# Loading x by token tiles, and the next tile's norm behind a tile's gates

### What does this kernel compute?

```python
def rmsnorm(x, w):
    xf = x.astype(jnp.float32)
    xf = xf * lax.rsqrt(jnp.mean(xf * xf, axis=-1, keepdims=True) + EPS)
    return (xf * w.astype(jnp.float32)).astype(x.dtype)

def swiglu(h, w_gate, w_up, w_down):
    return (jax.nn.silu(h @ w_gate) * (h @ w_up)) @ w_down

...
            x = x + 0.5 * swiglu(rmsnorm(x, ffn1_norm[i]), ffn1_w_gate[i], ffn1_w_up[i], ffn1_w_down[i])
            m, s5r, s5i, ssd1, conv1 = mixer(rmsnorm(x, mix_norm[i]), *st, *mix_params)
            x = x + m.astype(x.dtype)
            x = x + 0.5 * swiglu(rmsnorm(x, ffn2_norm[i]), ffn2_w_gate[i], ffn2_w_up[i], ffn2_w_down[i])
...
```

### Which lines change?

x is loaded as five transfers, one for a token tile, in place of eight. For the first group of the first feed-forward the gate and up weights come as three column pieces of 256, in turn with x: piece 1 is issued once x tile 0 has landed, piece 2 once tile 1 has; x tile 1 is issued once piece 0 has landed, tile 2 once piece 1 has. In both feed-forwards only tile 0's norm stands ahead of the first gates; within group 0 the norm of tile tt + 1 stands behind the gates and ups of tile tt, on all three engines, and ahead of tile tt's down products (TensorE) and their additions (VectorE).

```diff
--- before.py
+++ after.py
@@ -247,7 +247,7 @@
         N = 5 * w + tt
         for c in range(8):
             if w == 0:
-                act.wait_ge(sem("xload%d" % c), 16)
+                act.wait_ge(sem("xload%d" % tt), 16)
             if w in (1, 3):
                 act.wait_ge(sem("xadd"), ((w - 1) // 2 * 20 + 15 + tt) * 8 + c + 1)
             if N > 0:
@@ -308,7 +308,15 @@
         Wd = wd_d[f].rearrange("(fc p) d -> p fc d", p=128)
         if gi >= 2:
             pool.wait_ge(sem("down"), 8 * (20 * f + 5 * (gi - 1)))
-        for kc in (0, 4):
+        if L == 0:
+
+            for k in range(3):
+                if k:
+                    pool.wait_ge(sem("xload%d" % (k - 1)), 16)
+                cs = slice(256 * k, 256 * k + 256)
+                pool.dma_start(out=wg_s[0][:, :, cs], in_=Wg[:, :, cs]).then_inc(sem("wfirst%d" % k), 16)
+                pool.dma_start(out=wu_s[0][:, :, cs], in_=Wu[:, :, cs]).then_inc(sem("wfirst%d" % k), 16)
+        for kc in (0, 4) if L else ():
             pool.dma_start(out=wg_s[b][:, kc:kc + 4, :G * 128], in_=Wg[:, kc:kc + 4, c0 * 128:(c0 + G) * 128]).then_inc(sem("wg%d_%d" % (b, kc)), 16)
             pool.dma_start(out=wu_s[b][:, kc:kc + 4, :G * 128], in_=Wu[:, kc:kc + 4, c0 * 128:(c0 + G) * 128]).then_inc(sem("wu%d_%d" % (b, kc)), 16)
         pool.dma_start(out=wd_s[b][:, :G, :], in_=Wd[:, c0:c0 + G, :]).then_inc(sem("wd%d" % b), 16)
@@ -322,10 +330,13 @@
         for gi, (c0, G) in enumerate(GROUPS):
             b = gi % 2
             use = 16 * (2 * f + gi // 2 + 1)
+            usew = use if b else use - 16
             for tt, (t0, w) in enumerate(TT):
                 T = f * 20 + gi * 5 + tt
                 ab = T % 2
                 if gi == 0:
+                    if tt == 0:
+                        norm_pe(2 * f, 0, n)
                     pe.wait_ge(sem("nout"), 8 * (10 * f + tt + 1))
                 n0 = n
                 for fc in range(G):
@@ -334,21 +345,25 @@
                         pe.wait_ge(sem("sgd"), n - 1)
                     if gi == 3 and fc == 0 and tt:
                         pe.wait_ge(sem("nstd"), 10 * f + 5 + tt)
-                    if gi == 0 and fc == 0 and tt == 0:
-                        pe.wait_ge(sem("nstd"), 10 * f + 5)
+                    if gi == 0 and fc == 0:
+                        pe.wait_ge(sem("nstd"), 10 * f + tt + 1)
+                    if f == 0 and gi == 0 and tt == 0 and fc % 2 == 0:
+                        pe.wait_ge(sem("wfirst%d" % (fc // 2)), 32)
                     for kc in range(8):
-                        if tt == 0 and fc == 0 and kc % 4 == 0:
-                            pe.wait_ge(sem("wg%d_%d" % (b, kc)), use)
+                        if tt == 0 and fc == 0 and kc % 4 == 0 and (f or gi):
+                            pe.wait_ge(sem("wg%d_%d" % (b, kc)), usew)
                         mm = pe.matmul(pg[:, :w], wg_s[b][:, kc, fc * 128:(fc + 1) * 128], h[:, kc, t0:t0 + w], start=(kc == 0), stop=(kc == 7))
                     mm.then_inc(sem("gate"), 1)
                     if n >= 2:
                         pe.wait_ge(sem("prod"), n - 1)
                     for kc in range(8):
-                        if tt == 0 and fc == 0 and kc % 4 == 0:
-                            pe.wait_ge(sem("wu%d_%d" % (b, kc)), use)
+                        if tt == 0 and fc == 0 and kc % 4 == 0 and (f or gi):
+                            pe.wait_ge(sem("wu%d_%d" % (b, kc)), usew)
                         mm = pe.matmul(pu[:, :w], wu_s[b][:, kc, fc * 128:(fc + 1) * 128], h[:, kc, t0:t0 + w], start=(kc == 0), stop=(kc == 7))
                     mm.then_inc(sem("up"), 1)
                     n += 1
+                if gi == 0 and tt < 4:
+                    norm_pe(2 * f, tt + 1, n)
                 if tt == 0:
                     pe.wait_ge(sem("wd%d" % b), use)
                 for dc in range(8):
@@ -374,6 +389,8 @@
                         act.wait_ge(sem("prod"), n - 1)
                     act.activation(out=sg[n % 2][:, :w], in_=ps[n % 2][:, :w], func=AF.Silu).then_inc(sem("sgd"), 1)
                     n += 1
+                if gi == 0 and tt < 4:
+                    norm_act(2 * f, tt + 1)
                 if gi == 3:
                     norm_act(after, tt)
 
@@ -389,6 +406,8 @@
                     dve.wait_ge(sem("sgd"), n + 1)
                     dve.tensor_tensor(out=actb[T % 2][:, fc, :w], in0=ps[2 + n % 2][:, :w], in1=sg[n % 2][:, :w], op=ALU.mult).then_inc(sem("prod"), 1)
                     n += 1
+                if gi == 0 and tt < 4:
+                    norm_dve(2 * f, tt + 1)
                 for dc in range(8):
                     k = 8 * T + dc
                     dve.wait_ge(sem("down"), k + 1)
@@ -1397,8 +1416,6 @@
 
     def tensor_program():
         pe.wait_ge(sem("k0"), 2)
-        for tt in range(5):
-            norm_pe(0, tt, 0)
         ffn_pe(0, 1)
         phase_end(pe)
         phase_wait(pe, 1)
@@ -1411,14 +1428,11 @@
         s5_pe()
         phase_end(pe)
         phase_wait(pe, 4)
-        for tt in range(5):
-            norm_pe(2, tt, 0)
         ffn_pe(1, 3)
 
     def scalar_program():
         act.wait_ge(sem("k0"), 2)
-        for tt in range(5):
-            norm_act(0, tt)
+        norm_act(0, 0)
         ffn_act(0, 1)
         phase_end(act)
         phase_wait(act, 1)
@@ -1432,14 +1446,12 @@
         s5_act()
         phase_end(act)
         phase_wait(act, 4)
-        for tt in range(5):
-            norm_act(2, tt)
+        norm_act(2, 0)
         ffn_act(1, 3)
 
     def vector_program():
         dve.wait_ge(sem("c_normw"), 16)
-        for tt in range(5):
-            norm_dve(0, tt)
+        norm_dve(0, 0)
         ffn_dve(0, 1)
         phase_end(dve)
         phase_wait(dve, 1)
@@ -1452,8 +1464,7 @@
         s5_dve()
         phase_end(dve)
         phase_wait(dve, 4)
-        for tt in range(5):
-            norm_dve(2, tt)
+        norm_dve(2, 0)
         ffn_dve(1, 3)
 
     def gpsimd_program():
@@ -1475,8 +1486,10 @@
 
     def sync_program():
         sp.dma_start(out=normw, in_=normw_d).then_inc(sem("c_normw"), 16)
-        for c in range(8):
-            sp.dma_start(out=x[:, c, :], in_=xT_v[:, c, :]).then_inc(sem("xload%d" % c), 16)
+        for tt, (t0, n) in enumerate(TT):
+            if tt in (1, 2):
+                sp.wait_ge(sem("wfirst%d" % (tt - 1)), 32)
+            sp.dma_start(out=x[:, :, t0:t0 + n], in_=xT_v[:, :, t0:t0 + n]).then_inc(sem("xload%d" % tt), 16)
         phase_end(sp)
         phase_wait(sp, 1)
         ssd_sp()
```

### What did one profiled run look like?

One profiled execution on the slowest core, in us unless ns is written; L12 is line 12 of the kernel. 1 busy time (PEld: TensorE's weight loads), 2 busy tenths in 40 slices (PEclk: granted clock), 3 DMA queues, 4 the chain that ended last, 5 costly groups with the idle time before them and its releaser, 6 DMA issues.

```text
span 2611.6 us, 33370 instructions; the slowest of 8 cores (2570.3 to 2611.6 us)
## 1 busy us (share of the span) xinstructions
PE 1814.2 (69%) x10492; PEld 858.0 (33%) x10654; DVE 1122.4 (43%) x1914; ACT 737.7 (28%) x1293; POOL 509.4 (20%) x483
## 2 busy tenths in 40 slices
PE   2899999974576467645675466542247799999974
PEld 0344444432233233222332222221123244444432
DVE  3433333562144425452445133425997633333354
ACT  3111111332254325432443243334122411111232
POOL 1000000001244424442444234330160100000000
PEclk9999999986688678867886678766558799999987
DMA  9404030004324422442234333320521903130011
GB/s 217 61 1 73 1 49 1 1 1 65 60 61 82 86 46 60 80 81 44 59 79 77 51 53 56 51 55 36 62 44 30 145 1 54 20 49 1 1 65 69
DMA packets 141371, 139.09 MB, mean 53 GB/s; under 512 B 17004, under 2 KB 123244, under 8 KB 140140
## 3 DMA queue, kind: packets, MB, share of 16 engines
q1 hardware_dynamic: 100884, 81.83, 14.7%
q0 software_dynamic: 40320, 55.11, 14.4%
HBM read 163.81 MB, written 27.61 MB: 73 GB/s over the span
## 4 chain that ended last, share of the span: by engine, by line
PE 48%; DMA 17%; DVE 13%; issue 8%; ACT 6%; POOL 5%; SPq 1%; POOLq 1%; DVEq 1%; ACTq 0%
PE ps L362 12%; PE ps L349 12%; PE ps L342 11%; DMA arena<-a_scr 7%; PE ps L633 4%; DMA ssds<-arena 4%; DMA arena<-ssd 3%; PE ps L654 3%; POOL arena L576 2%; DVE h L283 2%; POOL arena L573 2%; DVE arena L279 2%; PE ps L642 1%; ACT arena L1081 1%; DMA x<-xT 1%
## 5 line engine op out<-in xcount | busy, mean ns | idle before, releaser
L349 PE MATMUL ps<-h,arena 128*128 128x512 bf16 (+1 forms) x1734 | 356.2, 347 | 38.8 <-DVE arena L390 37.1
L342 PE MATMUL ps<-h,arena 128*128 128x512 bf16 (+1 forms) x1728 | 355.2, 347 | 36.1 <-ACT arena L260 32.3
L633 PE MATMUL ps<-h,arena 128*128 128x512 bf16 (+1 forms) x1242 | 279.2, 381 | 89.3 <-ACT arena L820 81.0
L375 ACT ACTIVATE arena<-ps 128x512 f32<-128x512 f32 (+1 forms) x220 | 114.8, 523 | 795.2 <-PE ps L342 740.2
L362 PE MATMUL ps<-arena 128*128 128x512 bf16 (+1 forms) x1732 | 329.6, 342 | 7.0 <-DVE arena L390 4.4
L390 DVE TENSOR_TENSOR arena<-ps,arena 128x512 bf16<-128x512 f32 (+1 forms) x220 | 130.6, 598 | 457.3 <-PE ps L349 447.6
L395 DVE SCALAR_TENSOR_TENSOR x<-ps,x 128x512 f32<-128x512 f32 (+1 forms) x320 | 190.0, 598 | 136.6 <-PE ps L362 135.8
L349 PEld LDWEIGHTS ps<-h,arena 128*128 128x128 bf16 x1760 | 153.6, 100 | 211.1 <-issue 50.8
L342 PEld LDWEIGHTS ps<-h,arena 128*128 128x128 bf16 x1760 | 152.9, 99 | 205.7 <-issue 45.1
L990 DVE TENSOR_TENSOR arena<-arena,ps 128x384 f32<-128x384 f32 (+1 forms) x68 | 36.9, 542 | 420.1 <-PE ps L727 420.1
L573 POOL TENSOR_TENSOR arena<-arena 128x768 f32<-128x768 f32 (+1 forms) x68 | 98.9, 1454 | 582.0 <-DMA arena<-a_scr 491.2
(11 more groups left out here) (237 smaller groups left out, 2173.5 us busy)
## 6 DMA issues: line engine op xcount, KB each, us to landing
arena<-a_scr SPq DMA_DIRECT2D x64, 384.0 KB, 7.7
arena<-ssd SPq DMA_DIRECT2D x64, 192.0 KB, 2.5
ssds<-arena SPq DMA_DIRECT2D x64, 192.0 KB, 1.9
arena<-ffn_wg POOLq DMA_DIRECT2D x12, 768.0 KB, 22.7
arena<-ffn_wu POOLq DMA_DIRECT2D x12, 768.0 KB, 31.2
arena<-ffn_wd POOLq DMA_DIRECT2D x6, 1536.0 KB, 43.3
x<-xT SPq DMA_DIRECT2D x8, 1056.0 KB, 22.4
arena<-w_ssd POOLq DMA_DIRECT2D x32, 256.0 KB, 9.5
```

What stands on the lines that cost most here:

```text
L342: mm = pe.matmul(pg[:, :w], wg_s[b][:, kc, fc * 128:(fc + 1) * 128], h[:, kc, t0:t0 + w], start=(kc == 0), stop=(kc == 7))
L349: mm = pe.matmul(pu[:, :w], wu_s[b][:, kc, fc * 128:(fc + 1) * 128], h[:, kc, t0:t0 + w], start=(kc == 0), stop=(kc == 7))
L375: act.activation(out=sg[n % 2][:, :w], in_=ps[n % 2][:, :w], func=AF.Silu).then_inc(sem("sgd"), 1)
L633: mm = pe.matmul(bank[:, :n], wssd[cc][:, kc, :], h[:, kc, t0:t0 + n], start=(kc == 0), stop=(kc == 7))
```

### How long did it take before?

| what | value |
|---|---|
| time, median of 3 runs | 2605.92 us (2588.19 to 2610.84) |
| the profiled execution, its time | 2612.79 us |
| its span on the slowest core (core 4) | 2611.6 us |
| spans of the eight cores | 2570.3 to 2611.6 us |
| TensorE busy | 1814.2 us (69% of the span) |
| VectorE busy | 1122.4 us (43%) |
| ScalarE busy | 737.7 us (28%) |
| L395, one addition of a down product into x (mean, VectorE) | 598 ns |
| L279, the reciprocals (20 in all, VectorE) | 55.8 us |
| x<-xT, 8 transfers of 1056 KB, issue to landing (median) | 22.4 us |

### Faster or slower?

The edit cost 1.3% of the run time.

The changed kernel takes 2636.65 us (median of 5 runs) against 2605.92 before: 1.013 times the time, with a 95% interval of 1.0079 to 1.018. It is slower by 1.3%.

What follows compares the result with a forecast made beforehand. Each feed-forward was taken as bound by the chain of norms, then by TensorE once gates run. Boundaries 61 less gains 58 leaves 3, plus 15 for clock: 18 slower, 2624 us, range 2600 to 2650.

Steps and rivals of the forecast that it cites:

- What it gains: Start of both feed-forwards: waits ahead of the first gates removed, 40 us gained in the first, 18 in the second, together 58.
- What a boundary costs: Behind tile 0, 1 and 2's gates in each feed-forward: TensorE ends at 20.7 us where 10.45 were needed, 10 us more.
- 61 + 15: Three tile boundaries of each feed-forward: 61 us in all for TensorE's waits, plus 15 us for lost clock.
- The clock: After new 7 us idle stretches at six boundaries: TensorE restarts at a lower clock, 2.5 us each, 15 in all.
- The other side: Whole kernel: about 2590 us if first gates start by 25 us and clock holds; faster by over 1% had 0.05.

### Why was the prediction right, and where it was short?

The prediction was 2624 us, in a range of 2600 to 2650, slower by 18 us; measured were 2636.65, slower by 31, and the reason for which it is slower is the one that was given. Of the three outcomes with chances, the likeliest (within 1%, 0.55) did not come; slower by over 1%, which came, had 0.40.

**The main cause.** The change puts the norm of the next token tile between a tile's gates and its down products, on all three engines. With the new loads alone, and all norms ahead of the gates as before, the kernel takes 2576.65 us (0.9937 times before); with the same norms moved in among the gates, everything else as changed, 2569.88 (0.9841). Group 0 of the second feed-forward, where the change alters nothing but the norm's place, takes 167.5 us before, 192.5 changed, and 156.2 with the norm among the gates. The early start is won in full; the tile boundaries, and in the first feed-forward a late piece of weights too, cost more than it brings.

**What it gains: right.** The prediction put the first gates at about 31 us (40 us earlier) and the second feed-forward's 18 us earlier. Measured: 31.8 (40.0 earlier) and 17.7. Tile 0's x landed at 15 us, 2 later than estimated (core 0), but the chain from there to h was shorter than allowed for, and h was complete at 30.9 us, where 31 had been estimated.

**What a boundary costs: right.** The step was that TensorE, at the end of a tile's gates, waits 3.5 us for the next tile's squares, makes four down outputs, finds its PSUM buffers full until VectorE has finished the next tile's h, and takes 20.7 us where 10.45 were needed, with 2.5 more for the clock. The trace shows these pieces: 3.75 us to the first down product, 5.34 for four outputs, 6.60 idle, 7.54 for the rest, 23.05 in all, as the last products overlap the next gates a little. Six full boundaries at 12.6 us more are 76; 61 + 15 were forecast. One reading in it was too narrow: the full PSUM buffers are the place where the wait shows, not its cause. With VectorE's additions put ahead of its part of the norm, the down products ran through in 10.52 us, and the boundary still took 24.19, because the next gates then waited 9.92 us for h; that kernel took 2644.06 us (one run).

**What was missing: a term of the first tile.** The prediction let tile 0 of the first feed-forward cost one boundary. It took 26.4 us more, 13.8 of them beyond a boundary: 12.6 us on the mean of the cores (10.94 on core 0) of waiting for the third piece of the gate and up weights, then a start at half the clock. On core 0 the piece took 21.84 us from issue to landing because x tiles 2 to 4 were under way with it. With those tiles issued behind it, it landed in 11.7 us (core 3), the wait there was 0.66 us, group 0 ended 14.7 us sooner, and the kernel took 2618.01 us (one run). The Trainium skill (DMA: Bandwidth & Descriptors, Queues, rings and completion order) says that a DMA engine takes turns between the queues that have work for it; the two landing times, 21.84 and 11.7 us, agree with that, though they show the sharing and not the turns.

**The clock.** 2.5 us a boundary were estimated. At the end of tile 1 on core 0 the second four down outputs took 7.54 us against 5.34 for the first, 2.2 us more, after 6.60 us idle; the granted clock was 0.84 from 110 to 131 us. The Trainium skill (TensorE: Matmul & The Clock Gate, What's actually happening) says that the array's clock has a half-speed state to which idleness returns it, and that activity releases it; the trace agrees, with 3.57 us for eight products after 10.94 us of waiting (granted clock 0.50) against 1.89 for the next gates.

**The sum.** Inside the two feed-forwards the change costs 14.0 + 25.0 = 39 us, where 18 were forecast; 13.8 of the 21 between are the weight piece, and the rest is spread over group 0 of both, such as two short waits for weights in the second one's first tile (0.73 and 0.81 us on core 0). The whole came out 27.4 us longer on the mean of the cores, as 11.3 came back in the mixer between. When both kernels were profiled once more, it was 39 and 31 us. So part of what the sum lacked was made up where the prediction foresaw nothing. Whether those 8 to 11 us are scatter of the mixer, whose longest part differed by 11.5 us between two profiles of the same kernel, or a gain of the changed kernel, was not settled.

**The other side.** The prediction named as the way to end faster that the gates start by 25 us and the clock holds. Neither came: the gates started at 31.8 us, and the granted clock fell at the boundaries. What did make it faster was the norm a few blocks earlier (2569.88 us).

### What carries over to other kernels?

When a prologue is moved into a loop, count its latency, not its work: a chain over three engines that begins where the next stage needs its result costs most of its length at every pass. Here a chain of 15.9 us, from the first square to the end of h, made 23 us of a boundary that needs 10.45, and reordering VectorE's queue alone only moved the wait (24.2 us). Begin the chain so early that it ends under work that is there anyway: begun five blocks of gates sooner, the same instructions cost 1.9 us of TensorE. And when loads are cut to be first in time, look at what the other queue sends at the moment the last piece goes out. Here the two remedies, the norm among the gates and the x tiles behind the weights, were each run alone; what they bring together is not shown.

### What did the runs show of the hardware?

```profile
120.00:150.00 30.00, 29.82 (x114) 12.40 (x115) 11.73 (x14) 10.98 (x17) 0.00 (x0) 0.81 0.00 1
```

These two cores reached the second group of the first feed-forward at 205.3 and 207.1 us, the six others at 177.6 to 186.7. Why it was these two is not shown; the mean of the eight, 187.9 us (204.2 before), holds both kinds.
